# A hybrid decoder step on one core: input norms from token-major squares on ScalarE, a barrier taken out, and three projections that begin with the high passes of two blocks

## The chip, the cores and the metric

The kernel runs on one core of a Trainium2 chip. Its engines work side by side and meet through semaphores: TensorE (PE) multiplies matrices into PSUM, VectorE (DVE) and ScalarE (ACT) work element by element, GpSimd (POOL) does the same at lower speed, SyncE (SP) issues DMAs. The metric is the device time of one execution in microseconds (us). Before the change it was 2105.13 us, the median of 3 runs (2103.45 to 2111.82).

## The reference

One layer of a decoder, for a prompt of 1,024 tokens and 8 sequences of 8 new tokens each (1,088 tokens together), width 1,024:

```python
z  = rmsnorm(x, g_mix) @ w_in                       # then attention heads and mLSTM heads
h1 = x + concat(rmsnorm(att, g_attn_out), rmsnorm(ml, g_mlstm_out)) @ w_out
h2 = h1 + cross_attn(rmsnorm(h1, g_cross), mem_k, mem_v, w_cq, w_co)
hn = rmsnorm(h2, g_ffn)
h  = h2 + (silu(hn @ w_gate) * (hn @ w_up)) @ w_down
y  = rmsnorm(h, g_final)
# rmsnorm(x, g) = x / sqrt(mean(x * x) + 1e-6) * g, per token
```

## The kernel before

The residual stream lies transposed in SBUF: 128 rows of the width on the partitions, 8 blocks k along the width, the 1,088 tokens along the free side. The input comes token by token, nine tiles of 128 tokens (the last has the 64 sample tokens). `turn_tensor` turns them with TensorE, eight transposes of 128 by 128 a tile, and `turn_vector` copies them out of PSUM, in 18 halves. Both wait for the tiles in groups of three (`x_landed`).

A projection computes one block of 128 output columns at a time. To keep the precision of fp32 with the fast matmul format, weights and activations are split into a high and a low part, and three products are summed: high by high, weights high by activations low, weights low by activations high. `products` does these for one block: for each k three passes of three matmuls (token chunks of 384, 384 and 320), nine in all, 72 a block. A group below is one such pass of three. VectorE splits the weights (`split_at`: a cast to `weights_hi`, then a subtraction to `weights_lo`). ScalarE makes the activations' high part times the gain (`high`, into `x_hi`), VectorE their low part (`low`, into `x_lo`). Two weight buffers and two sets of three PSUM banks take turns: block b + 2 needs the split of b + 2, which waits until block b is computed, and the take of block b. The inverse norm is a factor per token and is multiplied in when a block is taken from PSUM (`take`), so a projection can run before the norm is known, but its first take can't.

The order on each engine is the order in which the program is written out; semaphores order the engines among each other. `c.meet()` is a barrier: every engine drains, adds one to `phase_done`, and waits until all four have.

Three places matter here.

*Start.* After the turns all engines meet (phase `turn`). Then ScalarE makes eight highs and four squares, GpSimd squares and adds the other four blocks (`x_squares_pool`), VectorE makes eight lows, splits the second weight block and adds up the squares (`x_sum_vector`). TensorE runs block 0, waiting for each low k (`lows`), then block 1, in which it sums the squares over the partitions with a matmul against ones (`sums_tensor` at k = 3, the tail of 64 tokens at k = 5). ScalarE makes the norm with a logarithm and an exponential (`rnorm_scalar`). SyncE stores the transposed residual after the meeting.

*Output projection* (`out_tensor_halves`). Each block is two halves of four k, one over the mLSTM part and one over the attention part, into separate banks. In block 0 each k waits for its low.

*Feed-forward.* The cross-attention output projection `co` adds its blocks to the residual (`proj_split_add`). In its last two turns VectorE splits the first two feed-forward blocks, each time ahead of the add. ScalarE squares each finished block of the residual; only after the last add does it make `x_hi`. Then `ffn_tensor` runs the first pair (a gate block and an up block), the gate block k by k behind the lows.

The loop of `products`, the waits of one block in `proj_tensor`, and the end of ScalarE's work before the feed-forward stage:

```python
for w, part in ((whi, 0), (whi, 1), (wlo, 0)):
    for c, (t0, n) in enumerate(chunks):
        mm = nc.tensor.matmul(PS[:, 3 * s + c, 0:n], w[:, slot, k0 + k], x[part][:, k0 + k, t0:t0 + n], ...)
...
pe.wait_ge(w_split, i * 2 + (n0 + s + 1))
if not first:
    pe.wait_ge(z_taken, i * 2 + (n0 - ffn_blocks + s - 1))
...
high(XT, xhi, 0, N, G_FFN)
square(act, XT, KB - 1, N, J["ffn"][0])
for k in range(1, KB):
    high(XT, xhi, k, N, G_FFN)
```

## Time and profile before

| what | value |
|---|---|
| median of 3 runs | 2105.13 us |
| profiled execution, its own time | 2106.17 us |
| its span, first to last instruction | 2104.4 us |
| TensorE busy | 1961.7 us, 93% of the span |
| VectorE, ScalarE, GpSimd busy | 959.7, 416.8, 93.6 us |
| mean granted TensorE clock | 0.961 |

TensorE is busy nearly everywhere, so the chain of work that ended last is the first thing to read, then the waits of TensorE by the engine that ended them, then the timeline at each. In a timeline row the first number is the start in us from the start of the span, the second the busy time; the bracket at its end is the idle time of the engine before the row and what ended it. The granted clock of TensorE is given as a share of 2.4 GHz: 1.00 is 2.4 GHz, 0.50 is 1.2 GHz, and a number between is a mean over a stretch with both.

### The profile page before, as it was taken

To read this page: it belongs to the slowest core of one execution; us is meant where nothing else is said; L and a number is where in the kernel's file an instruction comes from. 1 tells how busy PE (TensorE), PEld (TensorE's weight loads), DVE (VectorE), ACT (ScalarE), POOL (GpSimd) and SP (SyncE) were. 2 spreads that over 40 slices of the span, in tenths; PEclk is the share of its full clock that TensorE was granted. 3 is DMA by queue.
4 is the path that set the end of the run, shared out by engine and by line. 5 is a ranking of instruction groups with operands and counts; after the bars stand their busy time and mean duration, and the time that the engine had idled before them with its cause. 6 is when DMAs were issued, how large, how long until landed. Compare 5 with 4: busy or idle time off the path is not lost.

```text
span 2104.4 us, 30324 instructions
## 1 busy us (share of the span) xinstructions
PE 1961.7 (93%) x13198; PEld 1851.5 (88%) x13198; DVE 959.7 (46%) x1623; ACT 416.8 (20%) x781; POOL 93.6 (4%) x86
## 2 busy tenths in 40 slices
PE   5998887999888798999989898999999999999997
PEld 5997566999877568998978898999999999999987
DVE  7321764467256446783234235333343323433344
ACT  2102763011212143121034103010010000100026
POOL 4000003000001300300000000000000000000000
PEclk8999999999967799999999999999999999999998
DMA  4313821111055775143144111111111111111112
GB/s 123 129 40 106 293 88 45 40 40 42 3 180 218 290 320 175 41 130 110 40 170 161 31 40 40 40 42 38 50 50 35 46 50 40 45 38 50 43 35 85
DMA packets 165622, 188.56 MB, mean 90 GB/s; under 512 B 15663, under 2 KB 153423, under 8 KB 160794
## 3 DMA queue, kind: packets, MB, share of 16 engines
q1 hardware_dynamic: 164282, 157.89, 22.8%
q10 hardware_dynamic: 1248, 29.36, 3.7%
q8 instruction: 67, 1.10, 0.2%
q14 instruction: 25, 0.20, 0.0%
HBM read 170.46 MB, written 50.33 MB: 105 GB/s over the span
## 4 chain that ended last, share of the span: by engine, by line
PE 85%; DVE 8%; ACT 3%; DMA 2%; issue 1%; DVEq 0%; SPq 0%; ACTq 0%
PE psum L253 66%; PE psum L2144 2%; PE psum L485 2%; PE psum L1293 2%; PE psum L1747 1%; DVE x_lo L291 1%; PE psum L1768 1%; PE psum L509 1%; PE psum L1000 1%; PE psum L497 1%; PE psum L990 1%; PE psum L1308 1%; ACT wide L579 1%; DVE weights_lo L210 1%; PE psum L986 1%
## 5 line engine op out<-in xcount | busy, mean ns | idle before, releaser
L253 PE MATMUL psum<-x_lo,weights_hi 128*128 128x384 f32 (+1 forms) x2328 | 517.3, 330 | 0.0
L253 PE MATMUL psum<-x_hi,weights_hi 128*128 128x384 f32 (+1 forms) x2136 | 479.7, 333 | 33.6 <-DVE x_lo L291 23.3
L253 PE MATMUL psum<-x_hi,weights_lo 128*128 128x384 f32 (+1 forms) x2136 | 474.5, 330 | 0.0
L208 DVE CAST weights_hi<-weights_raw 128x1024 fp32r<-128x1024 f32 (+1 forms) x138 | 92.3, 669 | 728.6 <-PE psum L253 718.7
L253 PEld LDWEIGHTS psum<-x_hi,weights_hi 128*128 128x128 f32 x2136 | 368.6, 190 | 38.9 <-issue 27.1
L253 PEld LDWEIGHTS psum<-x_lo,weights_hi 128*128 128x128 f32 x2328 | 401.5, 189 | 0.0
L253 PEld LDWEIGHTS psum<-x_hi,weights_lo 128*128 128x128 f32 x2136 | 368.7, 190 | 0.0
L210 DVE TENSOR_TENSOR weights_lo<-weights_raw,weights_hi 128x1024 fp32r<-128x1024 f32 (+1 forms) x138 | 162.0, 1174 | 4.7
L2060 ACT ACTIVATE scratch<-scratch 128x1088 f32<-128x1088 f32 x22 | 24.5, 1115 | 419.8 <-DVE scratch L2074 419.8
L253 PE MATMUL psum<-hidden_hi,weights_hi 128*128 128x384 f32 (+1 forms) x432 | 95.2, 328 | 0.0
L253 PE MATMUL psum<-hidden_hi,weights_lo 128*128 128x384 f32 (+1 forms) x432 | 95.2, 328 | 0.0
L253 PE MATMUL psum<-hidden_lo,weights_hi 128*128 128x384 f32 (+1 forms) x432 | 95.2, 328 | 0.0
L2062 ACT ACTIVATE hidden_hi<-scratch 128x1088 fp32r<-128x1088 f32 x22 | 24.5, 1115 | 268.7 <-DVE scratch L2085 268.7
L253 PEld LDWEIGHTS psum<-hidden_hi,weights_hi 128*128 128x128 f32 x432 | 73.8, 188 | 0.0
L253 PEld LDWEIGHTS psum<-hidden_lo,weights_hi 128*128 128x128 f32 x432 | 73.8, 188 | 0.0
L253 PEld LDWEIGHTS psum<-hidden_hi,weights_lo 128*128 128x128 f32 x432 | 73.8, 188 | 0.0
L219 DVE TENSOR_TENSOR wide<-psum,scratch 128x384 f32<-128x384 f32 (+1 forms) x72 | 33.9, 527 | 38.5 <-PE psum L253 38.4
L579 ACT ACTIVATE wide<-psum 128x512 f32<-128x512 f32 (+3 forms) x96 | 42.0, 488 | 40.9 <-PE psum L497 40.8
L485 PE MATMUL psum<-wide 64*128 64x512 f32 (+3 forms) x192 | 42.2, 545 | 7.1 <-DVE small L535 4.6
L276 ACT ACTIVATE scratch<-residual_T 128x1088 f32<-128x1088 f32 x16 | 17.8, 1116 | 156.0 <-DVE residual_T L242 82.7
L509 PEld LDWEIGHTS psum<-wide 128*64 128x64 f32 x576 | 30.9, 137 | 18.4 <-ACT wide L579 9.9
L242 DVE TENSOR_TENSOR residual_T<-psum,residual_T 128x384 f32<-128x384 f32 (+1 forms) x96 | 45.2, 526 | 0.0
(347 smaller groups left out, 2372.2 us busy)
## 6 DMA issues: line engine op xcount, KB each, us to landing
weights_raw<-in_w_in_dram SPq DMA_DIRECT2D x28, 512.0 KB, 3.6
work<-in_cache_win_k_dram SPq DMA_DIRECT2D x6, 2048.0 KB, 12.2
weights_raw<-in_w_gate_dram SPq DMA_DIRECT2D x22, 512.0 KB, 3.7
weights_raw<-in_w_up_dram SPq DMA_DIRECT2D x22, 512.0 KB, 3.7
work<-in_cache_win_v_dram ACTq DMA_DIRECT2D x5, 2048.0 KB, 11.1
weights_raw<-in_w_down_dram SPq DMA_DIRECT2D x24, 384.0 KB, 3.2
weights_work<-in_cache_mem_k_dram SPq DMA_DIRECT2D x8, 1024.0 KB, 4.8
work<-in_cache_mem_v_dram SPq DMA_DIRECT2D x8, 1024.0 KB, 8.3
```

The lines of the kernel that those rows point to most:

```text
L208: nc.vector.tensor_copy(whi[:, w, 0:nk, :], raw[:, w, 0:nk, :]).then_inc(w_high, 1)
L210: nc.vector.tensor_tensor(wlo[:, w, 0:nk, :], raw[:, w, 0:nk, :], whi[:, w, 0:nk, :].bitcast(F32), ALU.subtract)\
L219: last = nc.vector.tensor_tensor(out, src, r, ALU.mult)
L242: last = nc.vector.tensor_tensor(out, PS[:, 3 * ((n0 + j) % 2) + c, 0:w], out, ALU.add)
L253: mm = nc.tensor.matmul(PS[:, 3 * s + c, 0:n], w[:, slot, k0 + k], x[part][:, k0 + k, t0:t0 + n], start=(k == 0 and w is whi and part == 0 ...
L485: mm = nc.tensor.matmul(PS[:, 2 * e + g, 0:n * P], aq[rows, p, qb * P:(qb + 1) * P], ak[rows, p, 512 * g:512 * g + n * P], start=True, sto ...
L509: mm = nc.tensor.matmul(PS[HD * e:HD * e + HD, 6 + u % 2, 0:P], vtok[:, j, (2 * p + e) * HD:(2 * p + e + 1) * HD], prob_T[:, u % 2, e, j * ...
L579: nc.scalar.activation(prob_T[:, u % 2, e, 512 * g:512 * g + n * P], PS[:, 4 + i % 2, 0:n * P], ACT.Copy)\
L1293: mm = nc.tensor.transpose(PS[:, half, j * P:(j + 1) * P], kb[:, 4 * half + j, p * P:(p + 1) * P], IDENT[:, :])
L2060: nc.scalar.activation(silu_g[:, q % 2], silu_g[:, q % 2], ACT.Silu).then_inc(silu_done, 1)
L2062: nc.scalar.activation(ghi[:, i], silu_g[:, q % 2], ACT.Copy).then_inc(h_high, 1)
L2144: mm = nc.tensor.matmul(PS[:, i % 4, 0:w], wk[:, k], x[:, k, t0:t0 + w], start=(k == 0 and a == 0), stop=(k == LK - 1 and a == 2))
```

## The change

*Start.* ScalarE squares the token tiles as they land, with the sum along the width taken by the same instruction (`token_sums_scalar`, one sum per token, on the partitions); a semaphore per tile (`tile_landed`) takes the place of one for three. After its eight highs it makes the inverse norms of 9 columns, and nine 128 by 128 matrices with these on the diagonal (`token_norms_scalar`). TensorE broadcasts them over the partitions by a matmul against ones, eight of 128 columns at k = 4 of a low pass, the tail at k = 6 (`norm_hook`), and ScalarE copies the result from PSUM to the place from which the takes read. The squares and sums on GpSimd and VectorE go, and so does the meeting after the turns; ScalarE starts the highs when the last copy of the turns is done, SyncE stores the residual after its own wait for that. VectorE splits the second weight block after three lows and not after eight.

*Three projections* (start, output, feed-forward) begin with `first_two` or the like: all high passes (weights high and low by `x_hi`) of the first block, those of the second, then the low passes (weights high by `x_lo`) of the first and of the second. A block is complete, and its semaphore `z_ready` rises, at the end of its low pass. In the output projection it is the two halves of block 0 that are treated so.

*Before the feed-forward stage* ScalarE makes the high part of each residual block right after its add, ahead of its square; VectorE puts the last add of a `proj_split_add` ahead of the split, and two of the sums between the lows. The broadcast of the sums moves to k = 7 of the second high pass, its tail to k = 2 of the first low pass.

```diff
                 if j + 2 < blocks:
                     split_at(dve, n0 + j + 2, nk)
-                else:
-                    split_next(j + 2 - blocks)
+                elif j + 1 < blocks:
+                    split_next(0)
                 dve.wait_ge(z_ready, n0 + j + 1)
                 for c, (t0, w) in enumerate(CHUNKS):
                     out = dst[:, j, t0:t0 + w]
                     last = nc.vector.tensor_tensor(out, PS[:, 3 * ((n0 + j) % 2) + c, 0:w], out, ALU.add)
                 last.then_inc(z_taken, 1)
-                after(j)
+                if j + 1 < blocks:
+                    after(j)
+                else:
+                    split_next(1)
+                    after(j)
...
+        def products_high(s, x, nk, chunks, made, slot=None, k0=0):
+
+            slot = s if slot is None else slot
+            for k in range(nk):
+                made(k)
+                for w in (whi, wlo):
+                    for c, (t0, n) in enumerate(chunks):
+                        nc.tensor.matmul(PS[:, 3 * s + c, 0:n], w[:, slot, k0 + k], x[0][:, k0 + k, t0:t0 + n],
+                                         start=(k == 0 and w is whi), stop=False)
+
+        def products_low(s, x, nk, chunks, made, slot=None, k0=0):
+
+            slot = s if slot is None else slot
+            for k in range(nk):
+                made(k)
+                for c, (t0, n) in enumerate(chunks):
+                    mm = nc.tensor.matmul(PS[:, 3 * s + c, 0:n], whi[:, slot, k0 + k], x[1][:, k0 + k, t0:t0 + n],
+                                          start=False, stop=(k == nk - 1))
+            return mm
+
+        def first_two(pe, x, n0, taken, high_made, low_made, second_high=lambda k: None, chunks=CHUNKS):
+
+            for s in range(2):
+                pe.wait_ge(w_split, n0 + s + 1)
+                if taken is not None:
+                    pe.wait_ge(z_taken, taken + s - 1)
+                products_high(s, x, KB, chunks, second_high if s else high_made)
+            products_low(0, x, KB, chunks, low_made).then_inc(z_ready, 1)
+            products_low(1, x, KB, chunks, lambda k: None).then_inc(z_ready, 1)
...
+            if first_high is not None:
+                first_two(pe, x, n0, n0 or None, first_high, before_first, chunks=chunks)
+            elif peel:
                 block(0, 0, n0 == 0, before_first or (lambda k: None))
...
+        def tile_landed(t):
+            return (x_landed, kc_landed, vc_landed)[t // 3][t % 3]
+
+        token_sums = SMALL[:, 48:48 + TT]
+        diag = cut(SC, 0, TT, P)
...
-                pe.wait_ge(x_landed[t // 3], 16 * (4 if t < 3 else 3))
+                pe.wait_ge(tile_landed(t), 16 if t else 32)
...
+        def token_sums_scalar(act):
+
+            act.wait_ge(sums_zeroed, 1)
+            for t in range(TT):
+                n = P if t < TT - 1 else NS
+                act.wait_ge(tile_landed(t), 16 if t else 32)
+                last = nc.scalar.activation(square_out[t][0:n], xs[0:n, t, :], ACT.Square, accum_out=token_sums[0:n, t:t + 1])
+            chains["act"](last)
+
+        def token_norms_scalar(act):
+
+            chain = chains["act"]
+            chain(nc.scalar.activation(token_sums, token_sums, ACT.Ln, bias=EPSC[:, 0:1], scale=1.0 / D))
+            chain(nc.scalar.activation(token_sums, token_sums, ACT.Exp, scale=-0.5))
+            act.wait_ge(x_turned, 2 * TT + 1)
+            for t in range(TT):
+                last = nc.scalar.activation(diag[:, t, :], IDENT[:, :], ACT.Copy, scale=token_sums[:, t:t + 1])
+            last.then_inc(norm_diag, 1)
+            act.wait_ge(bcast_ready, J["x"][1] + 1)
+            nc.scalar.activation(nr[:, 0:SEQ], PS[:, 6:8, :].rearrange("p a b -> p (a b)"), ACT.Copy).then_inc(sums_taken, 1)
+            act.wait_ge(tail_ready, 1)
+            nc.scalar.activation(nr[:, SEQ:N], PS[:, 6, 0:NS], ACT.Copy).then_inc(rnorm_ready, 1)
+
+        def norm_hook(pe, at, s0):
+
+            def before(k):
+                pe.wait_ge(n_low, s0 + k + 1)
+                if k == at:
+                    pe.wait_ge(norm_diag, 1)
+                    for t in range(TT - 1):
+                        mm = nc.tensor.matmul(PS[:, 6 + t // 4, (t % 4) * P:(t % 4 + 1) * P], ONES[:, :], diag[:, t, :], start=True, stop=True)
+                    mm.then_inc(bcast_ready, 1)
+                if k == at + 2:
+                    pe.wait_ge(sums_taken, 1)
+                    nc.tensor.matmul(PS[:, 6, 0:NS], ONES[:, :], diag[:, TT - 1, 0:NS], start=True, stop=True).then_inc(tail_ready, 1)
+            return before
...
-            pe.wait_ge(rnorm_ready, J["ml"][1] + 1)
...
                 if j:
                     pe.wait_ge(ml_half_taken, j)
-                products(0, (xhi, xlo), NP, CHUNKS, (lambda k: None) if j else ml_first, (n0 + j) % 2, NP).then_inc(ml_half_ready, 1)
                 if j:
+                    products(0, (xhi, xlo), NP, CHUNKS, lambda k: None, (n0 + j) % 2, NP).then_inc(ml_half_ready, 1)
                     pe.wait_ge(z_taken, n0 + j)
-                products(1, (xhi, xlo), NP, CHUNKS, (lambda k: None) if j else att_first, (n0 + j) % 2, 0).then_inc(z_ready, 1)
+                    products(1, (xhi, xlo), NP, CHUNKS, lambda k: None, (n0 + j) % 2, 0).then_inc(z_ready, 1)
+                else:
+                    products_high(0, (xhi, xlo), NP, CHUNKS, ml_high, n0 % 2, NP)
+                    pe.wait_ge(rnorm_ready, J["ml"][1] + 1)
+                    products_high(1, (xhi, xlo), NP, CHUNKS, att_high, n0 % 2, 0)
+                    products_low(0, (xhi, xlo), NP, CHUNKS, ml_first, n0 % 2, NP).then_inc(ml_half_ready, 1)
+                    products_low(1, (xhi, xlo), NP, CHUNKS, att_first, n0 % 2, 0).then_inc(z_ready, 1)
...
-            sp.wait_ge(phase_done, 4 * PH["turn"])
+            sp.wait_ge(x_taken, 2 * TT)
             sp.dma_start(XT_DRAM, XT0[:, :]).then_inc(xt_stored, 16)
...
             turn_tensor(pe)
-            c.meet()
-            proj_tensor(pe, (xhi, xlo), 4, NB["aq"], before_first=lows(pe, J["x"][2]), before_second=sums_hooks(pe, nacc, x_summed, 5, 0, 3, 5))
+            proj_tensor(pe, (xhi, xlo), 4, NB["aq"], before_first=norm_hook(pe, 4, J["x"][2]), first_high=highs(pe, J["x"][2]))
...
-            ffn_first = sums_hooks(pe, nacc, sq_summed, J["ffn"][0] + KB, 3, 3, 5, J["ffn"][2])
+            ffn_sums = sums_hooks(pe, nacc, sq_summed, J["ffn"][0] + KB, 3, 7, KB + 2)
+
+            def ffn_low(k):
+                pe.wait_ge(n_low, J["ffn"][2] + k + 1)
+                ffn_sums(KB + k)
+            ffn_first = (highs(pe, J["ffn"][2]), ffn_low, ffn_sums)
             for g, (nb, q0) in enumerate(groups):
-                ffn_tensor(pe, nb, NB[f"ffn{g}"], q0, NB["ffn0"] + g * KB, (lambda k: None) if g else ffn_first)
+                ffn_tensor(pe, nb, NB[f"ffn{g}"], q0, NB["ffn0"] + g * KB, None if g else ffn_first)
...
+            token_sums_scalar(act)
+            act.wait_ge(x_taken, 2 * TT + 1)
             for k in range(KB):
                 high(x0, xhi, k, N, G_MIX)
-            for k in range(4):
-                if k >= 2:
-                    act.wait_ge(x_summed, k - 1)
-                nc.scalar.activation(nsq[:, k % 2], x0[:, k], ACT.Square).then_inc(x_squared, 1)
-            rnorm_scalar(act, J["x"][1], 0)
+            token_norms_scalar(act)
...
-                if k + 1 < KB:
-                    square(act, XT, k, N, J["ffn"][0])
-            high(XT, xhi, 0, N, G_FFN)
-            square(act, XT, KB - 1, N, J["ffn"][0])
-            for k in range(1, KB):
                 high(XT, xhi, k, N, G_FFN)
+                square(act, XT, k, N, J["ffn"][0])
             rnorm_scalar(act, J["ffn"][1], 3)
...
-            c.meet()
             for k in range(KB):
                 low(dve, x0, xhi, xlo, k, N, G_MIX, J["x"][2])
-            split_at(dve, NB["aq"] + 1)
-            x_sum_vector(dve)
...
-                if j:
+                if 0 < j < KB - 1:
                     add_square(dve, nacc, j - 1, N, J["ffn"][0])
             proj_split_add(dve, XT, 8, NB["co"], KB, lambda s: split_at(dve, NB["ffn0"] + s), sum_ffn)
-            low(dve, XT, xhi, xlo, 0, N, G_FFN, J["ffn"][2])
-            low(dve, XT, xhi, xlo, 1, N, G_FFN, J["ffn"][2])
-            add_square(dve, nacc, KB - 1, N, J["ffn"][0])
-            for k in range(2, KB):
+            for k in range(KB):
                 low(dve, XT, xhi, xlo, k, N, G_FFN, J["ffn"][2])
+                if k in (4, 5):
+                    add_square(dve, nacc, KB + k - 6, N, J["ffn"][0])
...
```

VectorE at the start of the program, before (from the split of the first weight block; `x_lo` is a low, L2286 to L2289 are the sums of squares):

```order
L208 CAST weights_hi<-weights_raw 128x1024 [waits w_landed0]
L210 TENSOR_TENSOR weights_lo<-weights_raw,weights_hi 128x1024 [waits w_high]
L291 SCALAR_TENSOR_TENSOR x_lo<-residual_T_first,params_T,x_hi 128x1088 [waits norm_high,phase_done]
L291 SCALAR_TENSOR_TENSOR x_lo<-residual_T_first,params_T,x_hi 128x1088 [waits norm_high] x7
L208 CAST weights_hi<-weights_raw 128x1024 [waits w_landed1]
L210 TENSOR_TENSOR weights_lo<-weights_raw,weights_hi 128x1024 [waits w_high]
L2286 COPY scratch<-scratch 128x1088 [waits x_squared]
L2284 TENSOR_TENSOR scratch<-scratch 128x1088 [waits x_summed,x_squared] x3
L2289 TENSOR_TENSOR scratch<-scratch,wide 128x1088 [waits x_summed,pool_squares]
```

The same stretch of VectorE in the changed kernel:

```order
L208 CAST weights_hi<-weights_raw 128x1024 [waits w_landed0]
L210 TENSOR_TENSOR weights_lo<-weights_raw,weights_hi 128x1024 [waits w_high]
L328 SCALAR_TENSOR_TENSOR x_lo<-residual_T_first,params_T,x_hi 128x1088 [waits norm_high] x3
L208 CAST weights_hi<-weights_raw 128x1024 [waits w_landed1]
L210 TENSOR_TENSOR weights_lo<-weights_raw,weights_hi 128x1024 [waits w_high]
L328 SCALAR_TENSOR_TENSOR x_lo<-residual_T_first,params_T,x_hi 128x1088 [waits norm_high] x5
L208 CAST weights_hi<-weights_raw 128x1024 [waits z_ready,w_landed0,rnorm_ready]
```

The wait for the meeting and the five sums are gone, and the second split moved up between the third and the fourth low.

TensorE at the start, before: the first k of block 0 of the first projection.

```order
L253 MATMUL psum<-x_hi,weights_hi 128x384 x2
L253 MATMUL psum<-x_hi,weights_hi 128x320
L253 MATMUL psum<-x_lo,weights_hi 128x384 x2
L253 MATMUL psum<-x_lo,weights_hi 128x320
L253 MATMUL psum<-x_hi,weights_lo 128x384 x2
L253 MATMUL psum<-x_hi,weights_lo 128x320
```

TensorE in the changed kernel, where the high pass of block 1 ends and the low pass of block 0 begins:

```order
L268 MATMUL psum<-x_hi,weights_hi 128x384 x2
L268 MATMUL psum<-x_hi,weights_hi 128x320
L268 MATMUL psum<-x_hi,weights_lo 128x384 x2
L268 MATMUL psum<-x_hi,weights_lo 128x320
L277 MATMUL psum<-x_lo,weights_hi 128x384 x2
L277 MATMUL psum<-x_lo,weights_hi 128x320
```

The passes that read `x_lo` moved behind all those that read `x_hi`, over two blocks.

VectorE at the end of `co` and ahead of the feed-forward stage, before (L282 is the sum of two squares, L242 the add to the residual):

```order
L282 TENSOR_TENSOR scratch<-scratch 128x1088
L208 CAST weights_hi<-weights_raw 128x1024
L210 TENSOR_TENSOR weights_lo<-weights_raw,weights_hi 128x1024
L242 TENSOR_TENSOR residual_T<-psum,residual_T 128x384 x2
L242 TENSOR_TENSOR residual_T<-psum,residual_T 128x320
L282 TENSOR_TENSOR scratch<-scratch 128x1088
L291 SCALAR_TENSOR_TENSOR x_lo<-residual_T,params_T,x_hi 128x1088 x2
L282 TENSOR_TENSOR scratch<-scratch 128x1088
L291 SCALAR_TENSOR_TENSOR x_lo<-residual_T,params_T,x_hi 128x1088 x6
```

There in the changed kernel (L319 is the sum of squares, L328 the low):

```order
L319 TENSOR_TENSOR scratch<-scratch 128x1088
L242 TENSOR_TENSOR residual_T<-psum,residual_T 128x384 x2
L242 TENSOR_TENSOR residual_T<-psum,residual_T 128x320
L208 CAST weights_hi<-weights_raw 128x1024
L210 TENSOR_TENSOR weights_lo<-weights_raw,weights_hi 128x1024
L328 SCALAR_TENSOR_TENSOR x_lo<-residual_T,params_T,x_hi 128x1088 x5
L319 TENSOR_TENSOR scratch<-scratch 128x1088
L328 SCALAR_TENSOR_TENSOR x_lo<-residual_T,params_T,x_hi 128x1088
L319 TENSOR_TENSOR scratch<-scratch 128x1088
L328 SCALAR_TENSOR_TENSOR x_lo<-residual_T,params_T,x_hi 128x1088 x2
```

The last add moved ahead of the split, and the last two sums behind five and six of the lows.

## Rows read from the trace of the kernel before

**Rows 1.** Page, part 4: shares of the chain that ended last, by engine.

```profile
PE 85%; DVE 8%; ACT 3%; DMA 2%; issue 1%; DVEq 0%; SPq 0%; ACTq 0%
```

**Rows 2.** Waits of TensorE: waiter, whom it waited for; us in total, times, longest.

```profile
PE psum L253 <- DVE x_lo L291: 23.3, 8, 6.4
```

**Rows 3.** Windows: us, busy us by engine, granted clock, DMA share, GB/s.

```profile
27.00:31.00 4.00, 3.99 (x13) 3.69 (x14) 4.00 (x2) 4.00 (x5) 3.92 (x2) 0.54 0.02 4
...
1300.00:1400.00 100.00, 100.00 (x602) 100.00 (x602) 36.34 (x48) 8.92 (x8) 0.00 (x0) 1.00 0.14 41
```

**Rows 4.** Timeline of the start.

```profile
17.73 2.60 PE L357 MATMUL psum<-ident,wide 128*128 128x128 f32 x24 [1.17 <-DMA wide<-in_x_sample_dram]
...
22.37 1.22 DVE L210 TENSOR_TENSOR weights_lo<-weights_raw,weights_hi 128x1024 fp32r<-128x1024 f32 x1
...
23.68 8.85 ACT L287 ACTIVATE x_hi<-residual_T_first,params_T 128x1088 fp32r<-128x1088 f32 x8 [21.60 <-DVEq L183]
...
24.99 22.74 DVE L291 SCALAR_TENSOR_TENSOR x_lo<-residual_T_first,params_T,x_hi 128x1088 fp32r<-128x1088 f32 x8 [1.40 <-ACT x_hi L287]
...
27.01 1.24 PE L253 MATMUL psum<-x_hi,weights_hi 128*128 128x384 f32 x3 [6.45 <-DVE x_lo L291]
...
67.26 0.73 PE L253 MATMUL psum<-x_hi,weights_hi 128*128 128x384 f32 x3 [1.69 <-DVE wide L221]
```

**Rows 5.** The eight prompt tiles (line L340): ns of issue, us to landing.

```profile
L340 SPq DMA_DIRECT2D wide<-in_x_prompt_dram x8: 416/440/1001, 1.2 to 5.0; - x8
...
DMA to landing us min/median/max: 3.6/7.6/10.6
```

**Rows 6.** DMA issue of the first block of w_in (line L200, from 10.4 us).

```profile
L200 SPq DMA_DIRECT2D weights_raw<-in_w_in_dram x1: 430/430/430, 10.5 to 10.5; - x1
...
DMA to landing us min/median/max: 9.6/9.6/9.6
```

**Rows 7.** Lows by operand (line L291): ns min/median/max, first and last start.

```profile
L291 DVE SCALAR_TENSOR_TENSOR x_lo<-residual_T,params_T,x_hi x16: 1341/1344/1351, 914.6 to 1287.5; 128x1088 fp32r<-128x1088 f32 x16
L291 DVE SCALAR_TENSOR_TENSOR x_lo<-residual_T_first,params_T,x_hi x8: 1339/3083/3622, 25.0 to 46.4; 128x1088 fp32r<-128x1088 f32 x8
```

**Rows 8.** Timeline in the cross attention: 128-column fp32 matmuls.

```profile
1160.97 3.74 PE L1768 MATMUL psum<-scratch,wide 128*128 128x128 f32 x32
```

**Rows 9.** Timeline at the output projection.

```profile
794.39 8.84 ACT L287 ACTIVATE x_hi<-wide,params_T 128x1088 fp32r<-128x1088 f32 x8
...
797.54 1.23 DVE L210 TENSOR_TENSOR weights_lo<-weights_raw,weights_hi 128x1024 fp32r<-128x1024 f32 x1
...
800.17 1.25 PE L253 MATMUL psum<-x_hi,weights_hi 128*128 128x384 f32 x3 [5.19 <-DVE x_lo L291]
```

**Rows 10.** Timeline from the end of co to the third feed-forward block.

```profile
1271.29 0.65 PE L253 MATMUL psum<-cross_hi,weights_lo 128*128 128x384 f32 x3
...
1275.36 1.20 ACT L287 ACTIVATE x_hi<-residual_T,params_T 128x1088 fp32r<-128x1088 f32 x1 [10.87 <-DVE residual_T L242]
...
1278.10 1.25 PE L253 MATMUL psum<-x_hi,weights_hi 128*128 128x384 f32 x3 [6.16 <-DVE x_lo L291]
...
1283.56 0.65 PE L253 MATMUL psum<-x_hi,weights_hi 128*128 128x384 f32 x3
...
1285.05 1.88 PE L301 MATMUL psum<-scratch,ones 128*128 128x512 f32 x4
...
1286.36 1.06 PE L253 MATMUL psum<-x_hi,weights_hi 128*128 128x384 f32 x3
...
1286.96 1.27 ACT L313 ACTIVATE scratch<-psum,eps 128x512 f32<-128x512 f32 x2 [0.44 <-PE psum L301]
...
1291.75 1.11 ACT L317 ACTIVATE scratch<-scratch 128x1088 f32<-128x1088 f32 x1
...
1296.64 1.41 DVE L2074 TENSOR_TENSOR scratch<-psum,scratch 128x384 f32<-128x384 f32 x3
...
1306.48 0.66 PE L253 MATMUL psum<-x_hi,weights_hi 128*128 128x384 f32 x3
```

75 lines of the change are left out of this document (32 added, 43 removed).

## The prediction

> **What bounds the kernel now.** I read the chain of work that ended last first: 85% of the span is TensorE [rows 1]. So only places where TensorE stands still, or runs at its lower clock, can give time back. The waits of TensorE by whom it waited for come next: the largest entry by far is a projection waiting for the low parts `x_lo` that VectorE makes, 23.3 us in 8 waits [rows 2]. The windows then price a busy TensorE: in the feed-forward stage it is busy all of 100 us, 602 matmuls at a granted clock of 1.00 [rows 3], 0.166 us each, so a group of three (one weight block against the 1,088 tokens) is 0.50 us, a block of 8 k with three passes 24 groups or 12.0 us, and two blocks 24.0 us. From about there on nothing can be hidden any more, and whatever an earlier place gives back reaches the end. The stages between depend on each other by semaphores, not on the clock on the wall, so they move forward as a whole. The three places that the change touches are read from the timeline.
>
> **Place A, the start.** TensorE turns the last tiles from 17.73 us, starts the first projection at 27.01 and its third block at 67.26 [rows 4]: 40.3 us for two blocks that are worth 24.0. In that stretch it ran at a granted clock of 0.54 at first [rows 3], waited for VectorE's eight `x_lo` one by one (22.74 us from 24.99), and then waited for the norm before block three.
>
> What is removed: the barrier, the sum of squares on GpSimd, ScalarE and VectorE, and the wait for it. The start is set by three things.
> (1) The turns. The sample tile lands at 17.7 as before, since the DMAs keep their order; tiles 6 and 7 need no longer wait for it, and the last of the eight prompt tiles lands at 5.0 + 10.6 = 15.6 [rows 5]. So of the 24 transposes that came after 17.73 (2.60 us, 0.11 each), 8 remain; with a few short copies behind them I put the end of the turns near 19.5, an estimate. ScalarE's first high came at 23.68, behind the barrier [rows 4].
> (2) The weights. Block 0 of `w_in` is issued at 10.53 and lands 9.6 us later, at 20.1 [rows 6]; VectorE's split takes 1.9 us (in the row, the second of its two instructions ends at 23.59). So the split ends at 22.1 and TensorE starts at 22.2.
> (3) The high parts. ScalarE makes 8 in 8.85 us, 1.11 each [rows 4], from about 19.7: two are there at 22.2, and TensorE takes 1.0 us per k at full clock, so ScalarE ends first, at 28.6. The nine token squares go ahead of them; a tile has 1,024 columns, no more than a high part's 1,088, so about 1.1 us each, hidden behind the landing of the tiles (4.8 to 17.7). Only the last is late, and even at twice its price it ends before 20.
>
> Then TensorE runs high 0, high 1, low 0, low 1 without a gap, if the low parts are there in time. They took 3.08 us (median) beside GpSimd, 1.34 in the 16 instances elsewhere [rows 7]. GpSimd has no work here now, so I take 1.34: three lows, the second split and five lows run from 22.1 to 34.8, while TensorE wants the second split at 22.2 + 8 and the first low at 22.2 + 16. Bound from the other side: with 3.08 they end at 48.7, and TensorE would wait some 3 us. The Trainium skill (SBUF — State Buffer, Who interferes with whom) says that a VectorE instruction with two SBUF inputs and a GpSimd instruction that reads SBUF shut each other out for a whole instruction. By that rule, with which the two medians agree, the lows fall to 1.34 and the 3 us are not paid.
>
> What is added on TensorE: eight 128-column broadcasts in place of two of 512. The nearest row is 32 passes of 128 columns in fp32 in 3.74 us [rows 8], 0.117 each; eight matmuls of two passes are 1.9 us (the two of 512 took 1.3, the lower bound, [rows 10]). Two k later it waits until ScalarE has copied the 1,024 sums: ScalarE began 0.6 us after the sums left TensorE and took 1.27 in the feed-forward stage [rows 10]; against the 1.0 us of two k that leaves a wait of about 0.8; the tail and the restart after it, 0.5. Together 3.2. The diagonals are made long before (ScalarE is free from 28.6, needed at about 42).
>
> The clock: TensorE will have idled some 3 us when it starts; in the row from 27.00 it ran at 0.54 after an idle 6.45 us [rows 3, 4]. In the feed-forward stage six groups after such a gap took 1283.56 - 1278.10 = 5.46 us where 3.0 is the full rate [rows 10]. I take 2.3 us as lost, between 0 (no fall) and twice that. By the Trainium skill (TensorE: Matmul & The Clock Gate, Part 1) the half rate is the default that activity lifts; by that rule the loss is paid here too, and without it the sum below grows by 2.3.
>
> Sum for A: 22.2 + 24.0 + 2.3 + 3.2 = 51.7 for the start of block three against 67.26: **15.6 us**. What is late next: block three needs the split and the take of block 0, whose result now comes only 4.0 us (low 1) before block 1 ends. In the feed-forward stage the same pair ended 1296.64 + 1.41 = 1298.05, 3.6 us after block 0's end (1306.48 - 12.0) [rows 10]. That fits with 0.4 us to spare. The store of the residual moves from 50 to about 29 us on SyncE's queue, behind the load of block 3 and ahead of a load that waits until about 49: nobody waits for it.
>
> **Place B, the output projection.** TensorE starts its first block at 800.17, when the first low is there; the split ends at 1.23 us after 797.54 = 798.77 and the highs run on ScalarE from 794.39 [rows 9]. So it starts 1.3 us earlier. VectorE's order is unchanged: eight lows of 1.34 at most and a split of 1.9 end by 811.4, about when TensorE begins the low pass over the attention part (798.8, 10 us of groups and 2.5 of half rate make 811.3). Against that, the sums' tail is now two low k behind the sums (1.0 us) where it was two full k, so TensorE waits for ScalarE as at A, 0.8 us minus what the restart covers. I take **0.7 us**, between -0.5 and 1.3.
>
> **Place C, the first feed-forward pair.** The last group of the cross output projection starts at 1271.29; the next would start at 1271.79. Now TensorE starts at 1278.10, after the add, a high and a low of `x` [rows 10]. With the change the highs of blocks 0 to 6 are made while the projection runs, so the high pass starts at once and needs high 7 only at 1278.8 (it is there at about 1274.7, since the add now goes ahead of the split). The gap of 6.3 us goes, and with it the 2.5 us at the lower clock: **8.8 us**. VectorE: add, split (to 1275.4), five lows, a sum, a low, the last sum at 1285.7; TensorE wants the sums at 1286.8, and the first low at 1289.1. The broadcast stays 1.31 us long. The norm ended 5.9 us after ScalarE began it (1291.75 + 1.11 - 1286.96, with the tail two full k, 3.0 us, behind the sums); begun at 1288.7, it ends by 1294.6, and with the tail now 2.0 us behind at about 1293.4, just when block 0 is done. So VectorE's hand-over has the same 0.4 us to spare as at A, or costs up to 0.9.
>
> The later projections that use the re-ordered add and split (three `down` groups) gain nothing: their next block is ready already and the second has 12 us.
>
> **Sum:** 15.6 + 0.7 + 8.8 = 25.1 us. The profiled execution took 2106.17 us (span 2104.4), 1.04 over the median 2105.13; 2106.17 - 25.1 = 2081.1, and against the median 2080.0.
>
> **The rivals.**
> *The clock does not fall at the start.* The idle at A is about 3 us, shorter than those after which it had fallen (6.45 and 6.16 us in the brackets of [rows 4, 10]). Then A gives 17.9 and the time is 2077.7. Against it: the turns leave TensorE partly idle before.
> *The hand-over is late.* The 0.4 us are missed, or the lows stay at 3.08, or the start waits for the parameters: A gives 10 to 13, the time is 2083 to 2086. For it: three engines now meet within a microsecond. Against it: 1.34 wherever GpSimd is silent.
> *The change does nothing at the end:* gaps of equal size open later, for instance in a stage that waits for DMA. For it: TensorE's clock varies in the middle. Against it: no load in the stages between is issued by time. Time: 2100 to 2108.
> *Slower.* TensorE's clock is not granted back while it runs the two blocks at A and at C. At half rate a group takes 5.46 / 6 = 0.91 us; 48 groups then take 43.7 in place of 24.0, and A and C lose 17.4 and 19.7 against my sum: +37, so 2117. It decides from about 61 of the 96 groups on at half rate (25.1 / 0.41). Against it: in [rows 10] the clock came back after six groups.
>
> **How the numbers follow.** My forecast (2077.5 to 2083) 0.62; the clock rival and everything better 0.11; the late hand-over and other losses of up to 9 us 0.18; nothing at the end 0.06; slower 0.03. The range to hold 8 in 10 reaches over the first and most of the second and third: 2074 to 2088. About half a per cent (10.5 us) is what a measurement of this kernel can tell from no change: faster by more 0.92, within it 0.05, slower 0.03.
>
> **What would show it.** Right: first real matmul near 22, block three near 52, lows of 1.34 at the start, no gap of TensorE before the first feed-forward block, no half clock there. Wrong: lows over 2 us, a wait of TensorE for the take of block 0, an idle TensorE at a `norm_diag` or high wait, or a new wait of several microseconds anywhere after 52.

## The result, and the profile after

The kernel went from 2105.24 us (median of 4 runs) to 2078.79 us (2076.19 to 2082.27, 4 runs): a ratio of 0.9875 with a 95% interval of 0.9859 to 0.9891. The forecast was 2080.0, in a range of 2074 to 2088. The profiled execution took 2081.03 us with a span of 2079.2; the one before had 2106.17 and 2104.4, so the two traces differ by 25.2 us and the medians by 26.45.

Part 4 of the page of the changed kernel, the chain by engine: TensorE's share went up by one from [rows 1], VectorE's down by two. The list of waits below shows what went: time in which TensorE waited for VectorE.

```profile
PE 86%; DVE 6%; ACT 3%; DMA 2%; issue 1%; SPq 0%; DVEq 0%; ACTq 0%
```

The waits of TensorE in the changed kernel (waiter, whom it waited for; us, times, longest). The 23.3 us for `x_lo` of [rows 2] are gone from the list. In their place stand two waits for the split of the weights, 2.75 us at the start and 3.83 at the output projection:

```profile
PE psum L1096 <- DVE scratch L1180: 11.6, 9, 3.2
...
PE psum L268 <- DVE weights_lo L210: 6.6, 2, 3.8
```

VectorE's lows by operand in the changed kernel (ns min/median/max, first and last start), which answer to [rows 7]. The eight of the start now take what all others take:

```profile
L328 DVE SCALAR_TENSOR_TENSOR x_lo<-residual_T,params_T,x_hi x16: 1341/1345/1347, 896.7 to 1271.6; 128x1088 fp32r<-128x1088 f32 x16
L328 DVE SCALAR_TENSOR_TENSOR x_lo<-residual_T_first,params_T,x_hi x8: 1345/1345/1347, 20.5 to 31.2; 128x1088 fp32r<-128x1088 f32 x8
```

**Place A.** The timeline of the start, after (start, duration, engine, line, operands, count; in brackets the idle time before and who ended it). L268 is the high pass, L277 the low pass, L456 and L460 the broadcast of the inverse norms and its tail, L257 the third block. It answers to [rows 4]:

```profile
18.22 8.86 ACT L324 ACTIVATE x_hi<-residual_T_first,params_T 128x1088 fp32r<-128x1088 f32 x8 [0.81 <-DVE params_T L424]
...
19.31 1.23 DVE L210 TENSOR_TENSOR weights_lo<-weights_raw,weights_hi 128x1024 fp32r<-128x1024 f32 x1
...
20.59 1.27 PE L268 MATMUL psum<-x_hi,weights_hi 128*128 128x384 f32 x3 [2.75 <-DVE weights_lo L210]
...
26.08 0.66 PE L268 MATMUL psum<-x_hi,weights_hi 128*128 128x384 f32 x3
...
41.08 1.95 PE L456 MATMUL psum<-scratch,ones 128*128 128x128 f32 x16
...
43.06 1.03 ACT L445 ACTIVATE scratch<-psum 128x1024 f32<-128x1024 f32 x1 [10.06 <-PE psum L456]
...
44.23 0.41 PE L460 MATMUL psum<-scratch,ones 128*128 128x64 f32 x2 [0.22 <-ACT scratch L445]
...
47.70 1.42 DVE L221 SCALAR_TENSOR_TENSOR wide<-psum,scratch 128x384 f32<-128x384 f32 x3
...
49.53 0.66 PE L257 MATMUL psum<-x_hi,weights_hi 128*128 128x384 f32 x3
```

The third block starts at 49.53 where it started at 67.26: 17.7 us. The first six groups run at the lower clock: they take 26.08 - 20.59 = 5.49 us where full rate is 3.0. From the first group on TensorE has no wait but the 0.22.

**Place B.** The timeline around the output projection, after, which answers to [rows 9]: the last turns of the attention, the first group, and the first group of block 1:

```profile
777.22 0.44 PE L1437 MATMUL psum<-ident,wide 128*128 128x128 f32 x2 [0.50 <-ACT wide L1480]
...
781.49 1.27 PE L268 MATMUL psum<-x_hi,weights_hi 128*128 128x384 f32 x3 [3.83 <-DVE weights_lo L210]
...
797.92 0.41 PE L344 MATMUL psum<-att_sums,ones 128*128 128x64 f32 x2 [0.45 <-ACT scratch L350]
...
798.72 0.66 PE L257 MATMUL psum<-x_hi,weights_hi 128*128 128x384 f32 x3
```

From the turns to block 1 it is 798.72 - 777.22 = 21.50 us. Before, it was 816.58 - 794.55 = 22.03:

```profile
794.55 0.44 PE L1351 MATMUL psum<-ident,wide 128*128 128x128 f32 x2 [0.50 <-ACT wide L1394]
...
816.58 0.66 PE L253 MATMUL psum<-x_hi,weights_hi 128*128 128x384 f32 x3
```

The place gave 0.5 us between these two profiles.

**Place C.** The timeline from the end of the cross output projection to the third feed-forward block, after, which answers to [rows 10]:

```profile
1256.41 0.66 PE L257 MATMUL psum<-cross_hi,weights_lo 128*128 128x384 f32 x3
...
1256.91 0.66 PE L268 MATMUL psum<-x_hi,weights_hi 128*128 128x384 f32 x3
...
1271.91 1.88 PE L338 MATMUL psum<-scratch,ones 128*128 128x512 f32 x4
...
1281.02 1.41 DVE L2174 TENSOR_TENSOR scratch<-psum,scratch 128x384 f32<-128x384 f32 x3
...
1282.85 0.66 PE L257 MATMUL psum<-x_hi,weights_hi 128*128 128x384 f32 x3
```

There is no gap: the high pass follows the last group in 0.50 us. From the last group of the projection to the third block it is 26.44 us; before, 1306.48 - 1271.29 = 35.19. The place gave 8.75 us. This interval hardly varies: it is 26.42 to 26.44 us in all eleven profiles that have this part of the change, and 35.08 to 35.20 in the three that don't.

### The profile page after: what moved, and what is told of

It is laid out like the page before. It is cut to its first block, busy times and chain, and to the rows that moved or that the text cites. A ratio compares the mean times of both kernels' runs of the same rounds, so it can differ in the third digit from the quotient of the medians.

```text
span 2079.2 us, 30350 instructions
## 1 busy us (share of the span) xinstructions
PE 1958.1 (94%) x13210; PEld 1849.9 (89%) x13210; DVE 941.2 (45%) x1619; ACT 424.7 (20%) x804; POOL 72.7 (3%) x79
## 4 chain that ended last, share of the span: by engine, by line
PE 86%; DVE 6%; ACT 3%; DMA 2%; issue 1%; SPq 0%; DVEq 0%; ACTq 0%
PE psum L257 64%; PE psum L268 2%; PE psum L2244 2%; PE psum L573 2%; PE psum L1844 1%; PE psum L1379 1%; PE psum L1865 1%; PE psum L597 1%; PE psum L1088 1%; PE psum L585 1%; PE psum L1078 1%; PE psum L277 1%; PE psum L1394 1%; ACT wide L667 1%; DVE weights_lo L210 1%
## 5 line engine op out<-in xcount | busy, mean ns | idle before, releaser
L257 PE MATMUL psum<-x_lo,weights_hi 128*128 128x384 f32 (+1 forms) x2208 | 488.2, 329 | 0.0
L257 PE MATMUL psum<-x_hi,weights_hi 128*128 128x384 f32 (+1 forms) x2016 | 447.0, 329 | 8.6 <-DVE weights_lo L210 4.8
L257 PE MATMUL psum<-x_hi,weights_lo 128*128 128x384 f32 (+1 forms) x2016 | 445.1, 329 | 0.0
L257 PEld LDWEIGHTS psum<-x_lo,weights_hi 128*128 128x128 f32 x2208 | 378.7, 188 | 0.0
L257 PEld LDWEIGHTS psum<-x_hi,weights_hi 128*128 128x128 f32 x2016 | 345.4, 188 | 9.5 <-issue 5.4
L257 PEld LDWEIGHTS psum<-x_hi,weights_lo 128*128 128x128 f32 x2016 | 345.1, 188 | 0.0
L257 PE MATMUL psum<-hidden_hi,weights_hi 128*128 128x384 f32 (+1 forms) x432 | 95.2, 328 | 0.0
L257 PE MATMUL psum<-hidden_lo,weights_hi 128*128 128x384 f32 (+1 forms) x432 | 95.2, 328 | 0.0
L257 PE MATMUL psum<-hidden_hi,weights_lo 128*128 128x384 f32 (+1 forms) x432 | 95.2, 328 | 0.0
L257 PEld LDWEIGHTS psum<-hidden_hi,weights_lo 128*128 128x128 f32 x432 | 73.8, 188 | 0.0
L257 PEld LDWEIGHTS psum<-hidden_hi,weights_hi 128*128 128x128 f32 x432 | 73.8, 188 | 0.0
L257 PEld LDWEIGHTS psum<-hidden_lo,weights_hi 128*128 128x128 f32 x432 | 73.8, 188 | 0.0
L242 DVE TENSOR_TENSOR residual_T<-psum,residual_T 128x384 f32<-128x384 f32 (+1 forms) x96 | 45.2, 527 | 24.4 <-PE psum L257 24.4
L257 PE MATMUL psum<-cross_hi,weights_hi 128*128 128x384 f32 (+1 forms) x192 | 43.0, 332 | 2.9 <-DVEq L183 2.9
```

What stands on the lines that cost most here:

```text
L242: last = nc.vector.tensor_tensor(out, PS[:, 3 * ((n0 + j) % 2) + c, 0:w], out, ALU.add)
```

## The experiments

Each kernel is compared with the kernel before, run beside it; the ratio has its 95% interval.

### The three places one by one

**only_start**: the kernel before with place A of the change alone.

```diff
-            c.meet()
-            proj_tensor(pe, (xhi, xlo), 4, NB["aq"], before_first=lows(pe, J["x"][2]), before_second=sums_hooks(pe, nacc, x_summed, 5, 0, 3, 5))
+            proj_tensor(pe, (xhi, xlo), 4, NB["aq"], before_first=norm_hook(pe, 4, J["x"][2]), first_high=highs(pe, J["x"][2]))
...
```

> Only the start is changed (place A); the output projection and the feed-forward pair begin as before. If each place gives its own gain and the stages between merely move forward, A alone gives what the trace of the changed kernel shows there, 67.26 - 49.53 = 17.7 us, so about 2105.2 - 17.7 = 2087.5, with the third block of the first projection at 49.5 and TensorE idle 6.2 us again before the feed-forward stage. Rival: gains are partly given back between the places (the changed kernel moved forward by only 14.9 us when it reached the feed-forward stage); then the same loss is seen here and the time is nearer 2090. Rival: the places help each other; then A alone gives clearly less than 15.

Measured: 2091.04 us, ratio 0.994 (0.9923 to 0.9956), so some 12.6 us (9 to 16). Its third block starts at 48.42, 18.8 us ahead of [rows 4]. The 17.7 us of the theory lie outside the interval, so the first rival, that part of the gain is given back before the end, fits the time better. In the trace the last group of the cross output projection starts at 1254.47 against 1271.29, 16.8 us ahead, and the end comes 16.4 us ahead. That profile of the kernel before was 2.2 us slower than the median beside only_start (2106.17 against 2104.01), which makes up for some of the rest; no run shows where all of it went.

**only_ffn**: place C alone.

```diff
-                ffn_tensor(pe, nb, NB[f"ffn{g}"], q0, NB["ffn0"] + g * KB, (lambda k: None) if g else ffn_first)
+                ffn_tensor(pe, nb, NB[f"ffn{g}"], q0, NB["ffn0"] + g * KB, None if g else ffn_first)
...
```

> Only place C is changed: highs of the residual during the cross output projection, the last add ahead of the split, high passes of two blocks first. Main theory: the gap before the first feed-forward block and the half-rate groups go, 8.8 us: about 2096.4, and the start is as before, with the third block of the first projection at 67.3. It also shows the landing of the sample tile with the start of the kernel before: 17.7 if the later landing belongs to that start, 16.3 if it was chance of one execution.

Measured: 2092.28 us, ratio 0.995 (0.9932 to 0.9968), some 10.5 us (7 to 14). TensorE has no gap at the place. Its start is that of the kernel before, and yet its third block starts here:

```profile
66.00 0.73 PE L257 MATMUL psum<-x_hi,weights_hi 128*128 128x384 f32 x3 [1.69 <-DVE wide L221]
```

That is 1.26 us earlier than in [rows 4], with the same code: by so much one execution's landing times move place A's 17.7 us. Three profiles with the old start have the third block at 67.26, 66.62 (only_out) and 66.00, three with the new one at 49.53, 48.56 (after_again, below) and 48.42, so the place gives 16.5 to 18.8 us. No run takes place C apart, into the early highs, the add ahead of the split and the order of the passes.

**only_out**: place B alone.

```diff
-                products(1, (xhi, xlo), NP, CHUNKS, (lambda k: None) if j else att_first, (n0 + j) % 2, 0).then_inc(z_ready, 1)
+                    products_high(0, (xhi, xlo), NP, CHUNKS, ml_high, n0 % 2, NP)
+                    pe.wait_ge(rnorm_ready, J["ml"][1] + 1)
+                    products_high(1, (xhi, xlo), NP, CHUNKS, att_high, n0 % 2, 0)
+                    products_low(0, (xhi, xlo), NP, CHUNKS, ml_first, n0 % 2, NP).then_inc(ml_half_ready, 1)
+                    products_low(1, (xhi, xlo), NP, CHUNKS, att_first, n0 % 2, 0).then_inc(z_ready, 1)
...
```

> The kernel before with the change at the output projection alone: its two blocks begin with both high passes, no other part is changed. By the prediction's step for place B (0.7 us, between -0.5 and 1.3) the time is about 2104.4, and the trace shows TensorE beginning that projection about 1.3 us after its last work ahead of it is less, with the first high pass waiting for the weights' split (about 3.8 us of idle, as in the changed kernel) where before it waited for the first low part (5.2 us or so). A rival: the 0.5 us found between the shifts of the changed kernel is chance, and the place costs as much as it gives: 2105. The times cannot tell these two apart; the trace of the stage can.

Measured: 2103.65 us, ratio 0.9998 (0.9983 to 1.0013): nothing that a time can show. The timeline gives the same interval as in the changed kernel, 812.48 - 790.96 = 21.52 against 22.03 before:

```profile
790.96 0.44 PE L1384 MATMUL psum<-ident,wide 128*128 128x128 f32 x2 [0.50 <-ACT wide L1427]
795.23 1.28 PE L264 MATMUL psum<-x_hi,weights_hi 128*128 128x384 f32 x3 [3.83 <-DVE weights_lo L210]
...
812.48 0.66 PE L253 MATMUL psum<-x_hi,weights_hi 128*128 128x384 f32 x3
```

Over all profiles this interval is 20.5 to 21.8 us in seven with the new order and no added work there, and 21.7 to 22.1 in three with the old order: 0.7 us on average, but a single pair can show anything from nothing to 1.6.

The three add up to 12.6 + 10.5 + 0.4 = 23.5 us, the whole change to 26.3 (23 to 30): within the intervals, they add.

### What makes up place A

**pool_back**: the changed kernel, with GpSimd doing four squares and three additions of `x` at the start as before; nobody uses the result.

```diff
+            pool.wait_ge(x_taken, 2 * TT + 1)
+            chain(nc.gpsimd.tensor_tensor(px, x0[:, 4], x0[:, 4], ALU.mult))
+            for k in range(5, KB):
+                chain(nc.gpsimd.tensor_tensor(px_square, x0[:, k], x0[:, k], ALU.mult))
+                last = nc.gpsimd.tensor_tensor(px, px, px_square, ALU.add)
...
```

> The changed kernel with the seven squares and sums of before put back on GpSimd behind the turns, their result used by nobody. Theory (shared access of GpSimd and VectorE to SBUF): the eight lows at the start take about 3 us again where they took 1.35, they end near 47 in place of 32.5, and because the low passes come 16 us behind the high passes TensorE loses only some 1 to 2 us: third block near 51, about 2080.5. Rival: the lows were slow for another reason; then they stay at 1.35 and the third block at 49.5, 2078.8.

Measured: 2091.75 us, ratio 0.9944 (0.9927 to 0.9961): 13 us more than the changed kernel's, where 1 to 2 had been expected. The third block starts at 62.48. The timeline of its start shows why:

```profile
20.52 2.42 DVE L208 CAST weights_hi<-weights_raw 128x1024 fp32r<-128x1024 f32 x1 [0.21 <-DMA weights_raw<-in_w_in_dram]
...
22.97 2.90 DVE L210 TENSOR_TENSOR weights_lo<-weights_raw,weights_hi 128x1024 fp32r<-128x1024 f32 x1
...
25.80 10.18 DVE L328 SCALAR_TENSOR_TENSOR x_lo<-residual_T_first,params_T,x_hi 128x1088 fp32r<-128x1088 f32 x3
...
37.91 2.80 POOL L2374 TENSOR_TENSOR scratch<-scratch,pool_square 128x1088 f32<-128x1088 f32 x1
...
38.41 3.38 DVE L210 TENSOR_TENSOR weights_lo<-weights_raw,weights_hi 128x1024 fp32r<-128x1024 f32 x1
...
41.71 6.39 DVE L328 SCALAR_TENSOR_TENSOR x_lo<-residual_T_first,params_T,x_hi 128x1088 fp32r<-128x1088 f32 x5
...
41.84 0.82 PEld L268 LDWEIGHTS psum<-x_hi,weights_hi 128*128 128x128 f32 x3 [6.37 <-DVE weights_lo L210]
```

The first three lows are slow beside GpSimd, 10.18 / 3 = 3.4 us each, the five after it has ended take 6.39 / 5 = 1.28. But the splits are slow as well: the first instruction takes 2.42 us and not 0.69, the second 2.90 and 3.38, not 1.23. And the second split, which block 1's high pass waits for, stands behind three lows: it ends at 41.8, and TensorE waits 5.9 and 6.1 us for the two splits. Against the changed kernel's 49.53 the third block is 12.95 us later; 1.9 of that is a later landing of the weights (the first split starts at 20.52, there at 18.58), about 11.0 is GpSimd. By the Trainium skill (SBUF — State Buffer, Who interferes with whom) a VectorE instruction with two inputs in SBUF shuts out a GpSimd instruction that reads SBUF and is shut out by it; the subtraction and the low are such instructions, and the rows agree. The cast has one input and slows as well, which that sentence doesn't cover.

**old_passes**: the changed kernel, but the first projection goes block by block, three passes for each k behind its low part, with the broadcast of the norms at the beginning of its second block.

```diff
-            proj_tensor(pe, (xhi, xlo), 4, NB["aq"], before_first=norm_hook(pe, 4, J["x"][2]), first_high=highs(pe, J["x"][2]))
+            proj_tensor(pe, (xhi, xlo), 4, NB["aq"], before_first=lows(pe, J["x"][2]), before_second=norm_hook(pe, 0, 0))
```

> The changed kernel, but the first projection runs its two blocks one after the other, three passes per k, each k waiting for its low, as before; the norm's broadcast stands in block 1 at k = 0 and its tail at k = 2. Theory: with GpSimd silent the lows come faster than TensorE uses them, so the order of the passes is worth only the wait for the first low and a little: start of the first block at about 21.9 in place of 20.6, third block near 51, about 2080.3. Rival: the order of the passes is the main gain of the start; then the third block is at 55 or later, over 2084.

Measured: 2080.38 us, ratio 0.9897 (0.9879 to 0.9914). Its timeline: the first block waits for the first low, a low then costs 1.29 us against 1.50 for three passes, and the third block starts at 50.28, only 0.75 us later than in the changed kernel:

```profile
21.69 1.24 PE L257 MATMUL psum<-x_hi,weights_hi 128*128 128x384 f32 x3 [4.07 <-DVE x_lo L328]
...
50.28 0.66 PE L257 MATMUL psum<-x_hi,weights_hi 128*128 128x384 f32 x3
```

With GpSimd silent, the new order of the passes is worth about 1 us here: TensorE starts 1.1 us later, and the third block is 0.75 or 1.7 us later, by which of the changed kernel's two profiles it is held against (49.53 or 48.56). The rival that had the old order at 55 or later fell.

**barrier_back**: the changed kernel with the barrier behind the turns put back.

```diff
-        order = ["att_proj", "kv", "ml_proj", "gates", "chunks", "sample",
+        order = ["turn", "att_proj", "kv", "ml_proj", "gates", "chunks", "sample",
...
             turn_tensor(pe)
+            c.meet()
...
```

ScalarE meets behind its token squares, VectorE behind its first split.

> The changed kernel with the barrier behind the turns put back. Theory: the barrier holds ScalarE's first high part until every engine has arrived, as before, so the highs begin about 1.4 us later and the first high pass with them or a little later (about 22.0 where the changed kernel had 20.6), the third block at about 50.9 and the time about 2080.2. Rival 1: the weights' split decides the start whatever ScalarE does, and nothing moves: 2078.8. Rival 2: the barrier also keeps the parts of the norms apart from the turns and the third block comes 3 us or more later: 2082 or more.

Measured: 2079.91 us, ratio 0.9887 (0.986 to 0.9914). The parameters are copied at 18.90 and ScalarE's highs begin only at 21.39, 2.5 us later (0.35 in the changed kernel), and the highs and no longer the split release TensorE:

```profile
21.39 8.86 ACT L324 ACTIVATE x_hi<-residual_T_first,params_T 128x1088 fp32r<-128x1088 f32 x8 [3.06 <-DVEq L183]
...
22.73 1.25 PE L268 MATMUL psum<-x_hi,weights_hi 128*128 128x384 f32 x3 [3.87 <-ACT x_hi L324]
```

Its third block is at 51.76, 2.2 us after the changed kernel's, of which 1.0 is the later landing. So, put back alone into the changed kernel, GpSimd's work costs about 11.0 us at A, the barrier 1.2 and the old passes about 1. These prices aren't shares of the 17.7 us: GpSimd's is one of the new order, in which both splits fall into its time, and no run took its work out of the kernel before. What the cheaper norms gave was not tried either.

### The clock at the start, and what the end of the program makes of 2 us

**warm_start**: the changed kernel, with TensorE transposing the identity 28 times into an unread bank: four ahead of the last tile, four ahead of the parameters, twenty behind the turns.

```diff
+        def fill_tensor(n, bank):
+
+            for _ in range(n):
+                nc.tensor.transpose(PS[:, bank, 0:P], IDENT[:, :], IDENT[:, :])
...
             turn_tensor(pe)
+            fill_tensor(20, 7)
...
```

> The changed kernel with 28 transposes of the identity added on TensorE, into a bank of PSUM that nobody reads: 4 ahead of the sample tile's turns, 4 ahead of the parameters' turn, 20 behind the turns. They compute nothing that is used. Theory: the first six groups of the first projection run at half the clock because TensorE has been little busy ahead of them; with the added work the granted clock stays at 2.4 GHz, the six groups take 3.0 us in place of 5.45, the third block starts at about 47.1 and the time is about 2076.4. Rival 1: the clock at that place does not depend on the idle time right ahead, the six groups stay at 5.45 us and the time stays at 2078.8. Rival 2: the added transposes, slow at the low clock, end after the weights' split and put the start off: 2079 to 2082.

Measured: 2077.68 us, ratio 0.9882 (0.9857 to 0.9906). In the windows of 20 to 26 us (busy us by engine, granted clock, DMA share, GB/s) the changed kernel's clock is 0.51, nearly all of it the lower level of 1.2 GHz:

```profile
20.00:26.00 6.00, 5.41 (x18) 5.41 (x19) 5.96 (x6) 6.00 (x7) 0.00 (x0) 0.51 0.32 90
```

and warm_start's is 1.00, or 2.4 GHz, with 34 matmuls in place of 18:

```profile
20.00:26.00 6.00, 5.42 (x34) 5.18 (x32) 5.96 (x6) 6.00 (x6) 0.00 (x0) 1.00 0.31 87
```

Its first group and its third block:

```profile
20.82 0.76 PE L268 MATMUL psum<-x_hi,weights_hi 128*128 128x384 f32 x3 [0.58 <-DVE weights_lo L210]
...
47.37 0.66 PE L257 MATMUL psum<-x_hi,weights_hi 128*128 128x384 f32 x3
```

The cause is shown: with TensorE kept busy ahead of the first group (0.58 us of idle in place of 2.75), the six groups run at full rate. The page of the Trainium skill that the prediction drew on (TensorE: Matmul & The Clock Gate, Part 1: half rate is the default, lifted by activity) agrees with both windows. The median fell by 1.1 us only, less than the runs of one kernel differ.

**warm_both**: the same, and 28 transposes more at the beginning of the output projection.

```diff
         def out_tensor_halves(pe):
...
+            fill_tensor(28, 6)
```

> The kernel with the added transposes at the start, and 28 more at the beginning of the output projection, where TensorE waits 3.83 us for the weights' split; they compute nothing that is used. Theory: as at the start, the six groups behind that wait go from 5.45 to 3.0 us, so about 2.4 us less than the kernel with the added transposes at the start alone, about 2074.0 if both work. Rival 1: the clock there does not depend on the idle time, nothing moves against the first kernel. Rival 2: what is gained is given back in the cross attention, where the clock falls at other places than before: the stage's start moves by 2.4 us, the end by another amount.

Measured: 2078.51 us, ratio 0.988 (0.9854 to 0.9906). The six groups of the output projection run at full rate as well, 0.66 us in its rows where they were 1.11, and from the turns to block 1 it is 796.12 - 777.10 = 19.02 us where the changed kernel had 21.50. The time doesn't show it. To see why, three more kernels ran beside each other.

**after_again**, the changed kernel once more:

> The changed kernel once more, unchanged, beside the two with added transposes and the kernel before. It is there for the size of what differs from one execution to the next. Theory: its dependencies are fixed, so the start, the output projection and the feed-forward stage repeat their intervals (third block at about 49.5 where the parameters land alike, 3.83 us of wait ahead of the output projection, no gap ahead of the feed-forward stage), while the stretches at half clock between 540 and 1170 us fall elsewhere and move the end by some us; median about 2078.8 as before, single runs 3 us to either side. Rival: the intervals themselves change, and the parts of the gain read from one pair of profiles are not to be trusted.

**warm_both_again**, the kernel with 56 transposes once more:

> The kernel with 28 added transposes at the start and 28 ahead of the output projection again, now beside the changed kernel on the same chip. They compute nothing that is used. Both places gave back their six half-rate groups in the first look, 2.4 us each, yet the median fell by only 0.3 us against another call's. Theory: the gain is real and was hidden by the difference between calls, so about 4.5 us less than the changed kernel beside it (2074.3 where that has 2078.8). Rival: what is gained at these two places is lost again at others, where the clock then falls: less than 1.5 us between the two.

**warm_more**, with four more places filled:

```diff
+            fill_tensor(28, 0)
             gates_tensor(pe)
             state_turn_tensor(pe)
             pe.wait_ge(gates_read, 1)
+            fill_tensor(30, 0)
...
             cross_tensor(pe)
+            fill_tensor(20, 0)
             c.meet()
...
+            fill_tensor(20, 6)
             last_tensor(pe)
```

> The same with four more places filled, each where TensorE waits some 3 to 5 us ahead of a block of groups and then runs at half the clock: 28 transposes ahead of the gates' products (3.83 us of wait, three slow groups, 1.4 us lost), 30 ahead of the q and k projections behind them (4.78 us, five slow groups, 2.2 us), 20 ahead of the cross output projection (2.87 us, four slow groups, 1.7 us), 20 ahead of the last down blocks (2.69 us, some 1.5 us). They compute nothing that is used. Theory: each place runs at full rate, 6.8 us less than with two places, 11 us less than the changed kernel: about 2067.5. Rival 1: 30 transposes do not cover 4.78 us, and 20 not 2.87, so only half of it: 2071. Rival 2: the clock falls at other places for it, in the chunks between 540 and 730 us, and less than 2 us is left: 2073.

Measured: after_again 2079.09 us, ratio 0.9876 (0.986 to 0.9893); warm_both_again 2076.73, 0.9866 (0.9849 to 0.9882); warm_more 2075.78, 0.9866 (0.9849 to 0.9882). In after_again the start (20.57), the wait ahead of the output projection (3.84 us) and place C repeat. The third block doesn't:

```profile
48.56 0.66 PE L257 MATMUL psum<-x_hi,weights_hi 128*128 128x384 f32 x3
```

It comes 1 us earlier, because only four groups ran at the lower clock and not six (the fifth starts at 24.12, 1.55 us behind full rate and not 2.49). So there the rival holds: an interval with a low clock in it varies by about a us.

The two kernels with added work are 2.4 and 3.3 us under the changed kernel, where 4.5 and 11 were expected, and the intervals overlap; 2.4 lies between the theory and the rival of warm_both_again and decides neither. Behind all the filled places TensorE begins at full rate, but the last, ahead of the last down blocks, gave nothing: TensorE waits 1.94 us there for a low part that it waited 0.53 us for in the changed kernel, and from the first matmul to the end it is 73.54 us, against 73.52. Two more things are behind the small difference. The first is one filling of my own: the 30 transposes stood behind the wait for the gates, and this timeline of warm_more has them running until the projection's first group at 344.81, 4.0 us after the split that it needs (339.60 + 1.23):

```profile
338.88 0.69 DVE L208 CAST weights_hi<-weights_raw 128x1024 fp32r<-128x1024 f32 x1
...
338.90 6.16 PE L402 MATMUL psum<-ident 128*128 128x128 f32 x30 [2.72 <-DVE scratch L788]
339.60 1.23 DVE L210 TENSOR_TENSOR weights_lo<-weights_raw,weights_hi 128x1024 fp32r<-128x1024 f32 x1
```

The second is the stretch of chunks and attentions between the mixer's projections and the cross output projection. These are its windows, first in warm_both and then in warm_more:

```profile
539.00:1159.00 620.00, 561.17 (x4492) 498.97 (x4493) 325.17 (x553) 157.96 (x330) 52.38 (x61) 0.91 0.44 157
```

```profile
541.00:1152.00 611.00, 553.24 (x4513) 492.62 (x4512) 324.23 (x553) 157.25 (x329) 52.40 (x60) 0.93 0.45 159
```

The stretch from the first turn of the mixer to the first group of the cross output projection takes 1158.79 - 539.35 = 619.4 us in one and 1151.59 - 540.70 = 610.9 in the other, at a mean granted clock of 0.91 and 0.93:

```profile
539.35 1.09 PE L968 MATMUL psum<-ident,wide 128*128 128x128 f32 x8 [2.77 <-ACTq L183]
...
1158.79 1.27 PE L257 MATMUL psum<-cross_hi,weights_hi 128*128 128x384 f32 x3 [2.87 <-DVEq L183]
```

```profile
540.70 1.09 PE L968 MATMUL psum<-ident,wide 128*128 128x128 f32 x8 [2.77 <-ACTq L183]
...
1151.59 0.76 PE L257 MATMUL psum<-cross_hi,weights_hi 128*128 128x384 f32 x3 [0.69 <-DVEq L183]
```

The instructions are the same, but warm_more has 20 transposes more, ahead of the last group. Of the 8.5 us, 561.17 - 553.24 = 7.9 are TensorE's own busy time. In the changed kernel's two profiles the stretch is 619.3 and 616.6; in the kernel of the next experiment, which has the same code there as warm_more, it is 620.1. A place that is worth 2 us can't be seen in an end that this stretch moves by 9.

**warm_gates**: warm_more with the transposes put before the wait, into another bank.

```diff
             state_turn_tensor(pe)
+            fill_tensor(38, 6)
             pe.wait_ge(gates_read, 1)
-            fill_tensor(30, 0)
```

> The kernel with six filled places, with the transposes ahead of the q and k projections put before the wait for the gates to be read, into another bank, and 38 in place of 30. They compute nothing that is used. In the kernel before this one they stood behind that wait, began at 338.90 and ended at half the clock at 344.8, where the split that the projection needs was done at 340.8: the place lost 4.0 us to its own filling. Theory: begun at about 335.9 at the full clock, they end before 340.5, the projection starts at about 340.9 and runs at the full clock, and the time is 4 us less: about 2071.8 against 2075.8. Rival: the transposes begin at the half clock here too, or the stage between 540 and 1160 us takes the gain back: 2074 to 2076.

Measured: 2072.65 us, ratio 0.9849 (0.9828 to 0.9871), the lowest median of all, 6.4 us under after_again's, though the two didn't run beside each other; its interval still touches that one's. The place did what it should:

```profile
339.98 0.76 PE L257 MATMUL psum<-x_hi,weights_hi 128*128 128x384 f32 x3 [0.48 <-DVE weights_lo L210]
```

This first group of the projection runs at full rate and starts 6.03 us after the last group of the gates' products, where it was 9.88 in warm_more: 3.85 us less, 4 expected.

## Why the prediction was right, step by step

**The start of TensorE** was put at 22.2; it was 20.59, set by the split as forecast. The term was 1.6 us off: block 0 of the weights is issued at 9.66, not 10.53, and is there at 18.58 and not at 20.1. Both came from one execution's landing times, and only_ffn, which issues that block at 9.33, shows that these move by over 1 us with the code unchanged.

**The highs** began at 18.22 (19.7 forecast) and took 8.86 us; never late. **The lows** took 1.345 us, as forecast from those that ran without GpSimd. The bound on the other side was wrong: I had "some 3 us" if they stayed slow; pool_back measured about 11. What failed there is that I carried only the lows' price over, since in the kernel before the first split ended at 23.59, before GpSimd began:

```profile
23.72 2.00 POOL L2270 TENSOR_TENSOR wide<-residual_T_first 128x1088 f32<-128x1088 f32 x1 [23.28 <-DVEq L183]
```

In the new order both splits fall into GpSimd's time, and the second one gates a high pass. The forecast didn't hang on it, the range did: with slow lows the time would have been near pool_back's 2091.75, above its 2088.

**The half-rate loss** of 2.3 us was 2.49 (1.55 in after_again), and the rival by which the clock doesn't fall after so short an idle time fell: it had 2.75 us of idle. **The norm** was put at 3.2 us; from 20.59 to 49.53 there are 28.94, less 24.0 and 2.49 leaves 2.45. The passes took 1.95 as forecast; the wait of 0.8 was 0.22, as ScalarE began its copy 0.28 us after TensorE's next group (43.06 - 42.78), where the feed-forward stage had 0.6, and took 1.03 and not 1.27. **The hand-over** had "0.4 us to spare": VectorE's take ends at 47.70 + 1.42 = 49.12, TensorE moves on at 49.53. Right, and the tightest of all steps.

**Place B**: 0.7 forecast, 0.5 measured in two pairs of profiles, 0.7 on average over all. **Place C**: 8.8 forecast, 8.75 measured; the hand-over there ends at 1282.43, 0.42 us before TensorE needs it. The `down` groups gained nothing, as forecast: from the third feed-forward block to the first of the last down blocks it is 722.85 us before and 722.83 after.

**The sum**: 17.7 + 0.5 + 8.75 = 27.0 at the three places, 25.1 forecast. The traces' ends differ by 25.2 us. That the stages between "move forward as a whole" didn't hold: at the last group of the cross output projection the changed kernel is 1271.29 - 1256.41 = 14.9 us ahead, where A and B had given 18.2, so 3.3 were lost, and 1.6 came back at the last down blocks, where the lower clock fell on other groups than before. In only_start less reached the end than the place gave, too. That the sum met the median to 1.2 us is therefore partly luck: the start was under-estimated by 2.1 us, and what the middle does is worth more than that. "Nothing at the end" and "slower" fell: the clock came back after six groups.

## What to carry to other kernels

When an engine's instruction slows beside another engine, price every instruction of its queue that would fall into that time in the new order, and look for the one that a third engine waits for. Keep TensorE busy, if with nothing useful, through a wait ahead of a dense stretch, but only up to the moment when the wait ends. That this pays here is shown for the places, not for the time of the program, whose intervals still touch. And read a gain of a few microseconds from the interval between two named instructions, in more than one profile: the end of the program can't show it, and the interval doesn't show how much of it reaches the end.

## What the runs showed of the hardware

Beside GpSimd a cast of a weight block took 2.42 us in place of 0.69, a subtraction 2.90 to 3.38 in place of 1.23 and a low 3.4 in place of 1.3 (pool_back and the changed kernel). Behind turns that left TensorE idle in part and a last wait of 2.75 us, six groups ran at 1.2 GHz, four in another profile of the same kernel, and 28 transposes that compute nothing undid that. ScalarE's load of an activation table took 1.28 us in the changed kernel (from 27.10), and the next activation began 0.01 us later (28.39). And a stretch of some 615 us with the same code took 610.9 us in one profile (warm_more) and 620.1 in another (warm_gates).
